# Which ring slot an odd expert's up block and an even expert's down block are loaded into

**Trace summary.** The page is one execution under the profiler, slowest core; times in us unless marked ns, Lnnn a source line. Parts: engine busy times, 40 slices in busy tenths (PEclk is TensorE's granted clock), DMA queues, the critical chain, the costliest instruction groups (busy, mean ns, idle before and its releaser), DMA issues.

```text
span 1444.1 us, 20713 instructions
## 1 busy us (share of the span) xinstructions
PE 1306.9 (91%) x7694; PEld 809.8 (56%) x7695; DVE 571.7 (40%) x1234; ACT 432.8 (30%) x693; POOL 407.8 (28%) x190
## 2 busy tenths in 40 slices
PE   6999998889899899998889999699998979998985
PEld 6887787543334388776333344299886853343422
DVE  5598555522112243447223222376007062422224
ACT  4554443211111236443111111145445331111110
POOL 5893544100000067151000000169964710000000
PEclk9999999999999999999999999999999999999998
DMA  9565567899999995429499999986635479999962
GB/s 356 198 223 178 190 234 291 364 407 416 426 428 425 397 357 189 175 66 404 186 392 413 426 428 424 391 324 212 224 117 219 160 321 398 415 426 428 425 247 108
DMA packets 96829, 448.05 MB, mean 310 GB/s; under 512 B 8092, under 2 KB 10056, under 8 KB 77384
## 3 DMA queue, kind: packets, MB, share of 16 engines
q1 hardware_dynamic: 93056, 445.87, 77.9%
q10 hardware_dynamic: 3656, 0.57, 0.2%
HBM read 445.38 MB, written 1.05 MB: 309 GB/s over the span
## 4 chain that ended last, share of the span: by engine, by line
PE 62%; DMA 20%; DVE 9%; issue 3%; ACT 3%; POOL 2%; SPq 1%; DVEq 0%; ACTq 0%; POOLq 0%
PE ps L432 61%; DMA ring_hi<-in_moe_w_up 9%; DMA ring_lo<-in_w_up 8%; DMA ring_lo<-in_ada_w 3%; POOL WLO L2604 1%; SPq L1260 1%; DVE Z L2020 1%; DVE Z L2008 1%; DVE Z L2021 1%; DVE Z L2019 1%; DMA ring_lo<-in_w_ckv 1%; PE ps L454 1%; POOL RS L2573 1%; ACT WHI L1403 0%; PE ps L897 0%
## 5 line engine op out<-in xcount | busy, mean ns | idle before, releaser
L2604 POOL TENSOR_TENSOR WLO<-ring_lo,WHI 128x1024 fp32r<-128x1024 f32 (+1 forms) x154 | 376.9, 2464 | 675.2 <-ACT WHI L1403 673.4
L432 PE MATMUL ps<-ring_lo,Z 128*64 128x512 f32 x1328 | 435.4, 603 | 24.0 <-DMA ring_hi<-in_moe_w_up 5.3
L432 PE MATMUL ps<-ring_hi,Z 128*64 128x512 f32 x1072 | 379.7, 605 | 20.2 <-DMA ring_lo<-in_w_up 7.1
L432 PEld LDWEIGHTS ps<-ring_lo,Z 128*64 128x64 f32 x1328 | 137.8, 138 | 226.3 <-issue 208.2
L1403 ACT ACTIVATE WHI<-ring_lo 128x1024 fp32r<-128x1024 f32 (+1 forms) x160 | 166.3, 1049 | 204.5 <-PE ps L432 191.4
L432 PEld LDWEIGHTS ps<-ring_hi,Z 128*64 128x64 f32 x1072 | 116.0, 139 | 154.1 <-issue 139.3
L2271 DVE TENSOR_TENSOR Z<-ps,Z 64x512 f32<-64x512 f32 x48 | 33.1, 689 | 331.9 <-ACT Z L1610 325.4
L1610 ACT ACTIVATE Z<-ps 64x512 f32<-64x512 f32 x48 | 28.4, 591 | 344.2 <-PE ps L432 344.2
L432 PE MATMUL ps<-WHI,HTH 128*128 128x512 f32 x320 | 126.4, 395 | 5.0 <-DVE HTL L2473 1.6
L432 PE MATMUL ps<-WLO,HTH 128*128 128x512 f32 x320 | 125.1, 391 | 0.0
L432 PE MATMUL ps<-WHI,HTL 128*128 128x512 f32 x320 | 125.1, 391 | 0.0
(11 more groups left out here) (297 smaller groups left out, 1704.2 us busy)
## 6 DMA issues: line engine op xcount, KB each, us to landing
ring_lo<-in_ada_w SPq DMA_DIRECT2D x24, 2048.0 KB, 8.9
ring_lo<-in_moe_w_gate SPq DMA_DIRECT2D x22, 2048.0 KB, 15.8
ring_hi<-in_moe_w_up SPq DMA_DIRECT2D x20, 2048.0 KB, 17.5
ring_lo<-in_moe_w_down SPq DMA_DIRECT2D x15, 2048.0 KB, 16.1
ring_lo<-in_w_up SPq DMA_DIRECT2D x14, 2048.0 KB, 18.4
ring_hi<-in_moe_w_down SPq DMA_DIRECT2D x13, 2048.0 KB, 15.5
ring_lo<-in_ret_w_in SPq DMA_DIRECT2D x12, 2048.0 KB, 10.5
ring_hi<-in_w_gate SPq DMA_DIRECT2D x9, 2048.0 KB, 16.5
```

Of the source, the lines that this page charges most:

```text
L432: return nc.tensor.matmul(o, l, r, start=start, stop=stop, skip_group_check=True)
L2604: nc.gpsimd.tensor_tensor(WLO[:, q, 0:size], slot(r)[:, q * size:(q + 1) * size], WHI[:, q, 0:size].bitcast(F32), ALU.subtract).then_inc(S ...
```

**Starting point.**

| what | value |
|---|---|
| time, median of 3 (range) | 1450.96 us (1449.73 to 1451.45) |
| profiled execution, its own time | 1445.98 us |
| its span | 1444.1 us |
| granted TensorE clock, mean | 0.975 of full |
| TensorE matmul busy | 1306.9 us (91%) |
| HBM read | 445.38 MB, mean 309 GB/s with writes |
| transfer rate in 300 to 350, 350 to 400, 400 to 450 us | 403, 426, 429 GB/s |
| in 750 to 800, 800 to 850, 850 to 900 us | 418, 427, 425 GB/s |
| in 1200 to 1250, 1250 to 1300, 1300 to 1350 us | 406, 427, 429 GB/s |
| in 1350 to 1400 us | 309 GB/s |
| TensorE's wait for a landing after 1355 us | 1.6 us, once |

**Task.**

```python
y = jnp.zeros_like(t)                       # t: 256 tokens x 1024
for e in range(N_EXPERTS):                  # 16
    he = jax.nn.silu(t @ w_gate[e]) * (t @ w_up[e])
    y = y + combine[:, e:e + 1] * (he @ w_down[e])
# w_gate[e], w_up[e]: 1024 x 512; w_down[e]: 512 x 1024; 2,048 KB each
```

**Patch.** The first pair's slots stay. In the later pairs the odd expert's up block takes the slot that held the even expert's down block of the pair before, and the even expert's down block takes the slot that held the odd expert's up block; in pair 1, which follows the differently placed pair 0, the odd up takes the slot of pair 0's even down, the even down that of pair 0's odd gate, and the odd down that of pair 0's odd up. The waits of the loads are changed to the readers of the blocks that are now replaced. The order of the loads and all of TensorE's work stay.

```diff
         s = (low + hi, hi + low, low[:2] + hi + low[2:])[L]
-        first, odd = s[:6], [s[6]] + s[:5]
-        even = odd[:2] + [s[5]] + odd[3:]
+        first, odd = s[:6], [s[6], s[0], s[1], s[4], s[2], s[3]]
+        even = [s[6], s[0], s[5], s[2], s[4], s[3]]
         return [dict(zip(LOADS, first if p == 0 else odd if p % 2 else even)) for p in range(NE // 2)]
...
-                if (a, j) == (1, 1):
+                if (a, j) == (0, 2):
                     blocks(L, e - 1, 1)
...
                 elif (a, j) == (1, 0):
                     wait_moe(sp, L, "gu", e - 2)
                     sp.wait_ge(m(L, "x_gu"), blocks_done[2])
+                elif (a, j) == (1, 1):
+                    wait_expert_read(L, e - 2, 0, 2)
+                elif (a, j) == (0, 2):
+                    wait_expert_read(L, e - 1, 1, 1)
                 else:
                     wait_expert_read(L, e + (a - 2), a, j)
```

**Outcome.** Run time went up by 1.4%.

| what | before | after |
|---|---|---|
| time, median of 4 (range) | 1450.59 us (1449.73 to 1451.45) | 1468.62 us (1467.22 to 1473.95) |
| ratio after to before, 95% interval | | 1.0137 (1.0109 to 1.0165) |
| profiled execution: its own time, span | 1445.98, 1444.1 us | 1473.95, 1472.1 us |
| TensorE matmul busy, mean granted clock | 1306.9 us, 0.975 | 1316.0 us, 0.968 |
| HBM read, mean rate | 445.38 MB, 309 GB/s | 445.38 MB, 303 GB/s |

The change costs 18 us by the medians. The execution that was profiled after the change is the longest of its four, 5.3 us over their median, and the profiled one of before lies 4.6 us under its median. The two are 28 us apart, so the traces together show some 10 us that the medians do not have.

What follows compares the result with a forecast made beforehand. Transfers at about 428 GB/s were taken as the bound where the change acts. Start delays of 2, 3 and 4 us sum to 9 us, less 1 or 2 us of slack: 1458.5 us, within 1450 to 1467; slower 0.72.

Steps and rivals of the forecast that it cites:

- Transfers bound the layers, and a pause at their start is paid in full.: Expert layers: transfers are the bound, so a pause at a layer's start costs its full length unless filling an existing one.
- Places do not matter, only the wait.: All changed pairs: the prediction counted only which blocks each load waits for, and gave the slots themselves no term.
- The starts cost 2, 3 and 4 us, 9 in all.: Layer starts: later up loads of pair 1, pair 2 and pair 1 cost 2, 3 and 4 us, sum 9 us.
- The 2 us for the restart: Layer starts: 2 us estimated from issue of the late load until transfers flow again.
- pair 2's load pause the transfers in the second layer only: Second layer's start: pair 2's up load moves to 757.71 us; seven loads end at 794.0 instead of 791.1, 3 us.
- In the settled loop the later issue is harmless, since the downs end 3.6 us before the load ahead lands.: Settled loop: no cost, as down reads ended at 1292.80 us and the load ahead lands at 1296.4.
- TensorE's slack hides 1 or 2 us of it.: Layer starts: TensorE's own slack may hide 1 or 2 us of the summed 9 us.
- The earlier issue in the last pair and in the second layer brings nothing.: Up loads some 13 and 19 us earlier count nothing; rival, they shorten the chain to 1446 us; faster overall 0.12.

**Why the prediction had the direction and missed the size.**

The main cause of the slowdown: the odd expert's up block is loaded into the slot of the even expert's down block, so its load is issued only after the downs of the pair before, 10 to 14 us later than when it followed the odd expert's gate or up. That alone, with the old slots and only the waits added, took 1468.5 us, 1.27% over the kernel before (1.00 to 1.53), where the change itself took 1468.6 us, 1.37% over (1.09 to 1.65). The forecast had this mechanism and put 9 us on it less some slack; it measured 18 us. The step that failed is the third below, the size of the pauses at the layers' starts, and the fourth adds to it.

1. *Transfers bound the layers, and a pause at their start is paid in full.* Right. In the third layer after the change the transfers carry 5 GB/s in 1218 to 1224 us where they carried over 400 before at that point of the layer. TensorE was busy meanwhile, and still pair 3's odd up landed 5.9 us later, counted from the start of the stretch ahead of the layer.

2. *Places do not matter, only the wait.* This was taken for granted, and the kernel with the waits alone bears it out.

3. *The starts cost 2, 3 and 4 us, 9 in all.* The mechanism is right and these terms are mis-sized; this is the step that failed. Measured in the profiled executions, up to the landing of pair 3's odd up and less what was there ahead of the layer, they are 5.5 us (from 366.88 to 373.76, less 1.4), 3.6 us (791.09 to 804.30, less the 9.6 us by which the layer began later) and 5.9 us (1271.92 to 1293.18, less 15.4): 15 us. The times of issue were forecast within about 1 us. Short was the time from the issue of the late load to pair 3's landing, put at 2 us and 4.9 us for each load on the way:

   | layer | loads | forecast | measured | bytes carried meanwhile | lost against 427 GB/s |
   |---|---|---|---|---|---|
   | first | 13 | 65.7 us | 69.3 us (304.45 to 373.76) | 13.6 loads | 2.4 us |
   | second | 7 | 36.3 us | 38.1 us (766.18 to 804.30) | 7.5 loads | 1.5 us |
   | third | 13 | 65.7 us | 67.8 us (1225.36 to 1293.18) | 13.5 loads | 1.7 us |

   The last two columns are summed from the transfer rates of the trace after. The 2 us for the restart were about right. Not counted was that half a load of those queued behind is carried before the awaited one counts as landed, 2 to 3 us. The landings measured in the kernel before hold this already, and the forecast set a bare sum against them. The kernel before shows such a shortfall too: 2 us and 15 loads of 4.9 us from the restart at 1190.97 us end at 1266.5, and pair 3's odd up landed at 1271.92. A kernel with the delay in the pair behind the first alone, which meets the first and third layer, took 0.60% more (0.43 to 0.77), about 9 us, where the forecast's terms for these two make 6.

   The forecast let pair 2's load pause the transfers in the second layer only. For this change that was right: in the other two layers pair 1's pause has pushed the loads ahead back, and at pair 2's load no 2 us had less than 311 and 352 GB/s. It holds only there. With the wait in pair 2 alone the kernel took 0.77% more (0.59 to 0.94), some 11 us. With pair 1's delay undone in the changed kernel it still took 1.34% more than before (1.08 to 1.60), and the transfers fell to 8 and 0 GB/s ahead of pair 2's load in the first and third layer.

4. *In the settled loop the later issue is harmless, since the downs end 3.6 us before the load ahead lands.* Wrong, a smaller miss. With the wait in pairs 4 to 7 alone the kernel took 0.25% more (0.12 to 0.39), 3 to 4 us. In the profiled execution of after the third layer lost 2.2 us between pair 3 and pair 6 (90.3 against 88.1 us), the pairs lasting 30.8, 29.4 and 30.2 us instead of 29.4. A load "ahead" that counts as landing 3.6 us later does not keep the DMA engines full so long: the rate was down to 300 GB/s and the DMA engines' busy share to 0.85 in 1374 to 1377 us, before that load would have been through by the count of 4.9 us each (five loads from the landing at 1353.32: 1377.8 us). With the half load of step 3 taken off, an estimate, some 1 us of the 3.6 us is left. The Trainium skill, page "DMA: Bandwidth & Descriptors", section "Queues, rings and completion order", says that a copy is split over up to 16 rings, one on each DMA engine, and that descriptors are consumed in ring order on each engine. If the engines do not finish their parts together, some have nothing left while others still work on the last load. The sagging rate and busy share in the trace agree; no run here tells the engines apart.

5. *TensorE's slack hides 1 or 2 us of it.* No run shows such slack.

6. *The earlier issue in the last pair and in the second layer brings nothing.* Right, as far as it can be measured. The second layer's up load went out at 713.59 us, where 728.9 would answer to before (719.33 and the layer's delay of 9.6 us), so 15.3 us earlier instead of the 19 forecast; the transfers then stood still behind it, from about 720 to 728 us. The last pair's odd up load went out 12.5 us earlier, counted from pair 6's landing, where 13 were forecast. At the end of the kernel TensorE does the same pieces in the same order with 2.4 us of waiting for a load after 1375 us, against 1.6 us before. The kernel with the waits alone, which has neither of the two, is not slower than the change.

In the profiled execution alone, 4.5 us more lie behind pair 6's landing. They are the granted clock: 71 matmuls that took 15.11 us took 17.99, and 40 that took 8.66 took 10.36.

```profile
1383.62 10.36 PE ps L432 x40
...
1426.32 17.99 PE ps L432 x71
```

The granted clock there was 0.5 (1.2 GHz) from 1385 to 1388 us, just after TensorE had waited 2.4 us for the up block, and again in 1426 to 1432 us; in the kernel before, after a wait of 1.6 us, it stayed at 1.0 (2.4 GHz) through both pieces. The late load need not bring it on: in the kernel with the waits in pairs 2 to 7 alone, after a wait of 1.6 us, the same pieces took 8.64 and 15.11 us. How much of the median's 18 us is the clock stays open. The mean clock of the four executions was 0.968 to 0.970 (median 0.969), that of seven of the kernel before 0.970 to 0.976 (median 0.973). Ten executions of the kernel with the waits in pairs 4 to 7 ran from 1446.91 us at 0.978 to 1455.62 us at 0.970, about 1 us for each 0.001; by this, an estimate, some 4 us go with the clock, as its cause or its effect.

**What to carry to other kernels.**

When a ring of buffers feeds an engine at full memory rate, place each block where the block that is freed soonest stood, and count the distance from its release to the moment the queue runs dry, not to the moment the block is needed. A queue with one load left can already be partly dry. Never set a bare sum of bytes over rate against a landing from a trace: here it came out 2 to 5 us short, so count the same stretch in the trace of before in the same way and compare the two sums. Look first at the stage's start, where little is queued and a hole cannot be made up. A hole can stand in for the next one on the same stretch, so removing only the first of them may win nothing.

**What the runs showed of the hardware.**

Transfers come back within some 3 us of the issue that ends a hole. With the wait in pair 2 alone the load went out at 1248.73 us, and 1248 to 1250, 1250 to 1252 and 1252 to 1254 us had 115, 262 and 406 GB/s, where a running queue had 434. In the changed kernel the load went out at 1225.36 us, and 1226 to 1228 and 1228 to 1230 us had 254 and 426 GB/s. From such a restart to the landing of the seventh or thirteenth load, about half a load more was carried than had landed, and 1.5 to 2.4 us of transfer were lost against 427 GB/s. In the settled loop, where the next load was issued some 3 us ahead of the calculated end of the one before, the rate still fell from 426 to 300 GB/s for 3 us. TensorE's clock was granted at half for some 3 us behind a wait of 2.4 us for a load in the changed kernel; for the same matmuls it was granted in full behind a wait of 1.6 us in the kernel before and in the one with the waits in pairs 2 to 7 alone, and behind 1.9 us in the changed kernel with pair 0 placed for pair 1.
